# Six of the next head's 48 projection chunks move from the last scan step into the levels of the inverse

## The chip, the cores and the metric

The kernel runs on one core of a Trainium2 chip. The metric is the device time of one execution in microseconds (us), the median of several executions. Five engines run their own instruction streams side by side and wait for each other on semaphores: TensorE (PE; PEld is its weight load), VectorE (DVE), ScalarE (ACT), GpSimd (POOL) and SyncE (SP, which issues the DMA transfers). A profiled execution adds the time of every instruction and the clock that TensorE was granted.

## What is computed

One inference step of a two-layer backbone in fp32. The change lies in layer 1, a gated DeltaNet with 8 heads over 640 tokens (5 tiles of 128) in two directions. For every head:

```python
qkv = jax.nn.silu(depthwise_conv(proj[..., :QKV_DIM], conv_w))
q = l2_norm(...); k = l2_norm(...); v = ...
m = jnp.where(strict, einsum(kb, kc) * decay, 0.0)
tmat = triangular_solve(eye + m, eye)          # the inverse
...
def step(s, xs):                               # the scan over chunks
    v_new = u_i - w_i @ s
    o_i = (q_i * exp(g_i)) @ s + a_i @ v_new
    s = s * exp(g_last) + (k_i * exp(g_last - g_i)).T @ v_new
```

Around it stand layer 0 (attention and a convolution module), two mixture-of-experts stages and norms, which the change doesn't touch.

## The kernel before

All engines' streams are written out by hand, in program order; there is no scheduler. The eight heads follow one another in `heads_pe`, `heads_act`, `heads_dve`, `heads_pool` and `heads_sp`, one loop turn per head `h`. In a turn TensorE does four things for head `h`:

- the **levels of the inverse** (`levels`): the ten 128x128 triangular matrices (5 tiles, 2 directions) are inverted from 32x32 blocks upward. `blocks` issues 20 products of 32x32 per half `g` (L2237). Four levels come first; in each VectorE masks the products (L2651), TensorE multiplies again, VectorE subtracts and transposes (L2658, L2660). Then come products that join 32-blocks to 64 and 64 to 128 (L2266 to L2298), with copies by ScalarE (L2467, L2470, L2474, L2477) and VectorE (L2674, L2677) between them. In level 2 stand `query_products` (L2218) and `query_sums` (L2223);
- the **scan**, steps 0 to 4, both directions: `keys_on_state` (L2307), `solve` (L2313), `queries_on_state` (L2319), `values` (L2324, L2326), with VectorE's residuals (L2593), states (L2599) and outputs (L2615 to L2623) and ScalarE's new values (L2482, L2484) between them;
- for the next head `n = h + 1`: `k_to_tokens` (L2199), `kn_to_features`, `key_products`. ScalarE's key norms (L2436, L2438) and VectorE's `unit_inverses` (L2631 to L2636) and convolutions (L2547, L2550) belong to it;
- the next head's **projection**, in 48 chunks (`project`, L2175): six units of eight chunks, units 0, 2 and 4 with 384 columns a chunk, units 1, 3 and 5 with 256. They are handed out in order by `fill(m)`, which issues the next m chunks wherever it is called. Units alternate between two PSUM banks, and ScalarE empties a unit with `take_unit` (L2404 to L2407), so the first chunk of unit u waits on `hd_cp` until unit u-2 is copied out:

```python
                    if k == 0 and un >= 2:
                        count_wait(pe, "hd_cp", un - 1)
```

In the table of semaphores `hd_cp` is the hardware semaphore `mod_vec_ev`, the name that the order rows below show. ScalarE's stream is in order too: `take_unit(n, 2)` stands behind the key norms of head n and before the new values of step 2. The last turn (h = 7) fills with another projection (`project_z`).

SyncE loads the weights for head h + 2 (`head_weights`, L1956, three transfers of 512 KB) into the slot that head h's weights had: it waits on `hd_pj` for the last chunk of turn h - 1, in which head h was projected.

Of the kernel before, what the change touches and what calls it, by code (L numbers as in the profile page):

```python
# [112 lines left out]
def build_program(nc, I, O):  # L113
    with ExitStack() as ctx:
# [23 lines left out]
        def S(name):  # L138

            name = again.get(name, (name, 0))[0]  # L140
            if name not in sems:
                sems[name] = ctx.enter_context(nc.semaphore(name))
            return sems[name]

        def count_wait(eng, name, n):

            eng.wait_ge(S(name), n + again.get(name, (name, 0))[1])
# [39 lines left out]
        def bank(b, n=512, off=0):  # L187
            return psum[:, b * 512 + off:b * 512 + off + n]
# [1974 lines left out]
        def heads_pe(pe):  # L2163
# [27 lines left out]
            def tile_bank(t):  # L2191
                return bank(3, P) if t == 0 else bank(2, P, (t - 1) * P)
# [21 lines left out]
            def query_products(n):  # L2214
                count_wait(pe, "hd_nt", n + 1)
                count_wait(pe, "hd_silu", 3 * n + 2)
                for t in range(NT):
                    pe.matmul(tile_bank(t), knT[n % 2][:, t, :], qf[n % 2][:, cols(t):cols(t) + P], start=True, stop=True)  # L2218

            def query_sums(n):  # L2220
                count_wait(pe, "hd_sq", n + 1)
                for t in range(NT):
                    m = pe.matmul(bank(3, 1, P + t), qsq[:, cols(t):cols(t) + P], C("ones")[:, 0:1], start=True, stop=True)  # L2223
                m.then_inc(S("hd_kq"), 1)

            def v_to_tokens(n):
                count_wait(pe, "hd_silu", 3 * n + 3)
                count_wait(pe, "hd_at", n + 1)
                for t in range(NT):
                    m = pe.transpose(tile_bank(t), vf[:, cols(t):cols(t) + P], ident)  # L2230
                m.then_inc(S("hd_vT"), 1)

            def blocks(g, b, lhs, rhs):

                for i in range(5):
                    for q in range(4):
                        m = pe.matmul(bank(b, 32, 32 * i)[QD(q), :], lhs(5 * g + i, q), rhs(5 * g + i, q), start=True, stop=True)  # L2237
                return m

            def levels(h, fill):  # L2240
                if h >= 1:
                    count_wait(pe, "hd_o", 10 * h)
                    count_wait(pe, "hd_vn", 18 * h)
                for lev in range(1, 5):
                    for g in range(2):
                        count_wait(pe, "hd_t", 10 * h + 2 * (lev - 1) + g + 1)
                        blocks(g, 4 + g, lambda m, q: NTm[QD(q), m, QD(q)], lambda m, q: TTc[QD(q), m, :]).then_inc(S("hd_nt_t"), 1)
                    if lev == 2:
                        query_products(h)
                    else:  # L2250
                        fill(2 if lev == 1 else 1)
                    for g in range(2):
                        count_wait(pe, "hd_p", 11 * h + 2 * (lev - 1) + g + 1)
                        blocks(g, 6 + g, lambda m, q: UUc[QD(q), m, :], lambda m, q: PPc[QD(q), m, :]).then_inc(S("hd_tp"), 1)
                    if lev == 2:
                        query_sums(h)
                        fill(1)
                    else:
                        fill(2)

                for g in range(2):
                    count_wait(pe, "hd_t", 10 * h + 8 + g + 1)
                    for i in range(5):
                        for b in range(2):
                            o, n = pair(g, b)
                            m = pe.matmul(bank(4 + g, 32, 32 * i)[QD(o), :], NTm[QD(n), 5 * g + i, QD(o)], TTc[QD(n), 5 * g + i, :], start=True, stop=True)  # L2266
                    m.then_inc(S("hd_nt_t"), 1)
                fill(1)
                for g in range(2):
                    count_wait(pe, "hd_p", 11 * h + 8 + g + 1)  # L2270
                    o, n = pair(g, g)
                    for i in range(5):
                        m = pe.matmul(bank(6 + g, 32, 32 * i)[QD(o), :], UUc[QD(o), 5 * g + i, :], PPc[QD(o), 5 * g + i, :], start=True, stop=True)
                    m.then_inc(S("hd_tp"), 1)
                    for i in range(5):
                        for b in range(2):
                            o, n = pair(g, b)
                            m = pe.matmul(bank(4 + g, 32, 32 * i)[QD(n), :], PPc[QD(o), 5 * g + i, :], UUc[QD(o), 5 * g + i, :], start=True, stop=True)
                    m.then_inc(S("hd_ut"), 1)

                v_to_tokens(h)
                fill(1)
                count_wait(pe, "hd_own", 5 * h + 2)
                for g in range(2):
                    count_wait(pe, "hd_u", 7 * h + g + 1)
                    for i in range(5):
                        m = pe.matmul(bank(6 + g, 64, 64 * i)[OUT[g], :], NTm[IN[g], 5 * g + i, OUT[g]], TTp[IN[g], i, :], start=True, stop=True)  # L2287
                    m.then_inc(S("hd_nt_t"), 1)
                fill(2)
                count_wait(pe, "hd_own", 5 * h + 3)  # L2290
                count_wait(pe, "hd_u", 7 * h + 6)
                for g in range(2):
                    if g == 0:
                        count_wait(pe, "hd_p", 11 * h + 11)
                    else:
                        count_wait(pe, "hd_own", 5 * h + 4)
                    for i in range(5):
                        m = pe.matmul(bank(4 + g, 64, 64 * i)[IN[g], :], PP6[OUT[g], i, :], UU[OUT[g], 5 * g + i, OUT[g]], start=True, stop=True)  # L2298
                    m.then_inc(S("hd_ut"), 1)
# [9 lines left out]
            def solve(h, si):  # L2309
                for c, (t, d) in enumerate(STEPS[si]):  # L2310
                    if si > 0:
                        count_wait(pe, "hd_r", 8 * h + 2 * (si - 1) + c + 1)
                    pe.matmul(solved(c, si), UU[:, MAT[(t, d)], :], RR[:, c, :] if si > 0 else vt[h % 2][:, 0, :],  # L2313
                              start=True, stop=True).then_inc(S("hd_tr"), 1)
# [21 lines left out]
            for h in range(H):  # L2336
                n = h + 1
                more = n < H
                chunks = count()

                def fill(m):
                    for _ in range(m):
                        c = next(chunks)
                        if more:
                            project(n, c, c + 1)
                        else:
                            project_z(c, c + 1)

                levels(h, fill)
                fill(1)  # L2350
                count_wait(pe, "hd_u", 7 * (h + 1))
                count_wait(pe, "hd_own", 5 * (h + 1))
                count_wait(pe, "hd_v", h + 1)
                solve(h, 0)
                keys_on_state(h, 1)
                fill(3)
                values(h, 0)
                solve(h, 1)
                fill(3)
                queries_on_state(h, 1)  # L2360
                values(h, 1)
                fill(1)
                if more:
                    k_to_tokens(n)
                fill(1)
                keys_on_state(h, 2)
                fill(2)
                solve(h, 2)
                fill(2)
                queries_on_state(h, 2)  # L2370
                values(h, 2)
                if more:
                    kn_to_features(n)
                fill(2)
                keys_on_state(h, 3)
                fill(2)
                solve(h, 3)
                fill(1)
                if more:
                    key_products(n)  # L2380
                fill(1)
                queries_on_state(h, 3)
                values(h, 3)
                fill(3)
                keys_on_state(h, 4)
                fill(3)
                solve(h, 4)
                fill(3)
                queries_on_state(h, 4)
                values(h, 4)  # L2390
                fill(5)
            barrier(pe, "pe", "heads1")

        def heads_act(act):
# [511 lines left out]
```

## Time and profile before

| | us |
|---|---|
| median of 3 runs | 1571.39 (1569.69 to 1573.22) |
| span of the profiled execution | 1566.2 |
| median less that span | 5.2 |
| TensorE busy in the span | 1435.6 (92%) |
| heads 0 to 6, first level to the next head's first level | 435.85 |

The execution's own time is known only as its span, from the first instruction to the last; the 5.2 us to the median hold what lies around the span and the difference between executions. "Busy" counts a stalled matmul as busy, so a full TensorE still may be slower than it could be. A head is numbered as in the code, 0 to 7, and starts with its first 32x32 product.

### The profile page before, as it was taken

Reading aid. Unit: us, or ns where it says so; the run is one execution under the profiler, and the core shown is the slowest. Engines: PE = TensorE matmul, PEld = TensorE weight load, DVE = VectorE, ACT = ScalarE, POOL = GpSimd, SP = SyncE. Lnnn points to the kernel's source line nnn. Section 1 sums busy time; section 2 is a strip of 40 time slices with the busy share of each in tenths; the row PEclk is TensorE's granted clock in tenths of the full one; section 3 lists DMA queues with packets and bytes.
Section 4 is the critical chain, followed back from the end, with each engine's and each line's share of the span. In section 5 each row is a group of like instructions: output and inputs, shape, how many; then the busy total and the mean of one; then the engine's idle time right before and its main releaser. Section 6 shows DMA issues by size and latency. Waiting matters only on the chain.

```text
span 1566.2 us, 34014 instructions
## 1 busy us (share of the span) xinstructions
PE 1435.6 (92%) x14702; PEld 1013.3 (65%) x14702; DVE 808.9 (52%) x1591; ACT 473.1 (30%) x1061; POOL 202.2 (13%) x201
## 2 busy tenths in 40 slices
PE   4999989999999998779999998898989999999994
PEld 3555567645588886557676776776755445688883
DVE  2477678725533433536565665556635435443432
ACT  3101755403100000554455555544521202000000
POOL 2200020101221211131011011010100002122111
PEclk9999999999999999989899998999999999999998
DMA  9953663142999999530102101201012424999994
GB/s 344 334 178 120 215 225 128 56 163 84 305 343 337 345 341 348 158 106 23 46 25 63 46 22 46 66 22 60 23 42 107 150 83 161 316 344 341 340 292 113
DMA packets 165173, 268.68 MB, mean 172 GB/s; under 512 B 7712, under 2 KB 107304, under 8 KB 164352
## 3 DMA queue, kind: packets, MB, share of 16 engines
q1 hardware_dynamic: 149024, 206.29, 39.0%
q0 software_dynamic: 16000, 60.23, 13.1%
q8 instruction: 116, 1.90, 0.5%
q14 instruction: 33, 0.27, 0.1%
HBM read 237.45 MB, written 36.36 MB: 175 GB/s over the span
## 4 chain that ended last, share of the span: by engine, by line
PE 74%; DVE 10%; issue 5%; ACT 4%; DMA 3%; DVEq 2%; SPq 1%; POOL 0%; ACTq 0%; POOLq 0%
PE psum L1729 14%; PE psum L978 8%; PE psum L2175 8%; PE psum L1740 7%; PE psum L630 5%; PE psum L2237 4%; PE psum L2187 2%; PE psum L338 2%; PE psum L2734 2%; PE psum L528 2%; PE psum L1721 2%; PE psum L994 2%; PE psum L1005 1%; PE psum L1017 1%; DVE modN L2550 1%
## 5 line engine op out<-in xcount | busy, mean ns | idle before, releaser
L2175 PE MATMUL psum<-hT,ring 128*128 128x384 f32 (+1 forms) x736 | 243.1, 455 | 1.3 <-issue 0.7
L2175 PEld LDWEIGHTS psum<-hT,ring 128*128 128x128 f32 x736 | 128.9, 195 | 35.5 <-issue 3.4
L1729 PEld LDWEIGHTS psum<-arena,ring 128*128 128x128 f32 x1152 | 131.1, 192 | 12.3 <-issue 10.3
L1729 PE MATMUL psum<-arena,ring 128*128 128x128 f32 x1152 | 131.9, 275 | 4.7 <-DVE arena L1770 4.7
L1808 DVE TENSOR_TENSOR arena<-arena,psum 128x256 f32<-128x256 f32 x34 | 14.3, 421 | 211.7 <-PE psum L1729 211.7
L787 DVE SCALAR_TENSOR_TENSOR arena<-arena,params_sb 128x655 f32<-128x655 f32 x120 | 106.1, 906 | 6.3 <-issue 0.9
L2237 PEld LDWEIGHTS psum<-arena 32*32 32x32 f32 x5120 | 55.9, 111 | 62.8 <-issue 33.2
L1670 POOL DMA_INDIRECT ysum<-arena,small x34 | 53.9, 1587 | 285.3 <-DVE arena L1778 284.7
L2237 PE MATMUL psum<-arena 32*32 32x32 f32 x5120 | 65.0, 201 | 24.5 <-issue 13.3
L1791 ACT ACTIVATE arena<-psum 128x256 f32<-128x256 f32 x34 | 13.1, 384 | 222.7 <-PE psum L1729 222.7
L630 PE MATMUL psum<-hT,ring 128*128 128x512 f32 (+1 forms) x256 | 72.1, 438 | 0.7 <-ACT modN L458 0.7
L978 PE MATMUL psum<-ring,hT 128*128 128x512 f32 x160 | 70.7, 596 | 1.2 <-ACTq L213 1.2
L978 PE MATMUL psum<-ring,arena 128*128 128x512 f32 x160 | 70.9, 596 | 1.0 <-ACTq L213 1.0
L1770 ACT COPY arena<-psum 128x512 f32<-128x512 f32 x34 | 19.9, 586 | 168.3 <-PE psum L1721 168.3
L1740 PE MATMUL psum<-ring,arena 128*128 128x512 f32 x144 | 65.0, 594 | 1.3 <-DVE arena L1808 1.3
L1729 PEld LDWEIGHTS psum<-arena,hT 128*128 128x128 f32 x512 | 58.4, 192 | 3.8 <-issue 3.8
L1729 PEld LDWEIGHTS psum<-arena 128*128 128x128 f32 x512 | 58.4, 192 | 3.8 <-issue 3.8
L2714 POOL TENSOR_TENSOR arena<-arena,consts_sb 128x640 f32<-128x640 f32 x8 | 10.5, 1318 | 386.1 <-PE psum L2287 384.7
L1740 PE MATMUL psum<-modN,arena 128*128 128x512 f32 x128 | 57.8, 594 | 1.2 <-DVE arena L1808 1.2
L1729 PE MATMUL psum<-arena,hT 128*128 128x128 f32 x512 | 58.5, 275 | 0.0
L1729 PE MATMUL psum<-arena 128*128 128x128 f32 x512 | 58.5, 275 | 0.0
L630 PEld LDWEIGHTS psum<-hT,ring 128*128 128x128 f32 x256 | 38.3, 191 | 30.8 <-issue 30.8
(485 smaller groups left out, 2619.2 us busy)
## 6 DMA issues: line engine op xcount, KB each, us to landing
arena<-in_w_mod SPq DMA_DIRECT2D x18, 1024.0 KB, 5.2
ring<-in_m_w_gate SPq DMA_DIRECT2D x18, 1024.0 KB, 11.8
ring<-in_m_w_up SPq DMA_DIRECT2D x18, 1024.0 KB, 17.4
ring<-in_m_w_down SPq DMA_DIRECT2D x18, 1024.0 KB, 14.8
ring<-in_w_mod SPq DMA_DIRECT2D x17, 1024.0 KB, 5.3
modN<-in_m_w_down SPq DMA_DIRECT2D x16, 1024.0 KB, 16.1
ring<-in_c_w_in SPq DMA_DIRECT2D x24, 512.0 KB, 7.0
arena<-in_m_w_gate SPq DMA_DIRECT2D x8, 1024.0 KB
```

Of the source, the lines that this page charges most:

```text
L338: m = pe.matmul(out[32 * j:32 * j + 2, :], cond[:, k, :], w[:, c0:c0 + P], start=(k == 0), stop=(k == KC - 1))
L528: m = pe.matmul(bank(t, LAT), hT[:, k, tok(t)], ring[:, 0, k * LAT:(k + 1) * LAT], start=(k == 0), stop=(k == KC - 1))
L630: m = pe.matmul(out, ring[:, s, c0:c0 + P], hT[:, k, o:o + n], start=(k == 0), stop=(k == KC - 1))
L787: m = dve.scalar_tensor_tensor(out=acc[:, fc, :], in0=src, scalar=conv_w(fc, k), in1=acc[:, fc, :], op0=ALU.mult, op1=ALU.add)
L978: m = pe.matmul(out_bank(l, n), lhs[:, k, tok(t)], ring[:, OUT_SLOT[l][nb], k * 512:(k + 1) * 512], start=(k == 0), stop=(k == KC - 1))
L994: m = pe.matmul(bank(b, n0), qT[0:QK, h, tok(qt)], kT[0:QK, h, k0 * P:k0 * P + n0], start=True, stop=True)
L1670: pool.indirect_dma_start(out=ysum[l], out_offset=bass.IndirectOffsetOnAxis(ap=idx, axis=0), in_=yb[q], in_offset=None, compute_op=ALU.add ...
L1721: m = pe.transpose(bank(half, P, j * P), xg[s][:, k * P:(k + 1) * P], ident)
L1729: m = pe.matmul(bank((2, 4)[half] + (1, 3)[half] * q, P, f * P), gu_slot[s][:, c0:c0 + P], xgT[:, q, k, :], start=(k == 0), stop=(k == KC ...
L1740: m = pe.matmul(bank(5 + nb), hidT[:, q, k, :], dn_slot[s][:, k * D + nb * 512:k * D + nb * 512 + 512], start=(k == 0), stop=(k == 1))
L2175: m = pe.matmul(bank(un % 2, w), ring[:, s, c0k:c0k + P], hT[:, k, o:o + w], start=(k == 0), stop=(k == KC - 1))
L2237: m = pe.matmul(bank(b, 32, 32 * i)[QD(q), :], lhs(5 * g + i, q), rhs(5 * g + i, q), start=True, stop=True)
```

## The change

`levels` takes a third argument `m`, 1 in heads 0 to 6 and 0 in head 7. It adds one chunk to six of the eight `fill` calls inside the four levels (both of levels 1 and 2, the first of levels 3 and 4). Level 2 had no `fill` after `query_products`; it has one now. At the end of the scan three `fill(3)` become `fill(2)` and the final `fill(5)` becomes `fill(2)`. The chunks keep their order, so every chunk from the third on is issued earlier, by up to six places.

```diff
-            def levels(h, fill):
+            def levels(h, fill, m):
...
                     if lev == 2:
                         query_products(h)
+                        fill(m)
                     else:
-                        fill(2 if lev == 1 else 1)
+                        fill((2 if lev == 1 else 1) + m)
...
                     if lev == 2:
                         query_sums(h)
-                        fill(1)
+                        fill(1 + m)
                     else:
-                        fill(2)
+                        fill(2 + m if lev == 1 else 2)
...
-                levels(h, fill)
+                early = 1 if more else 0
+                levels(h, fill, early)
...
                 values(h, 3)
-                fill(3)
+                fill(3 - early)
                 keys_on_state(h, 4)
-                fill(3)
+                fill(3 - early)
                 solve(h, 4)
-                fill(3)
+                fill(3 - early)
                 queries_on_state(h, 4)
                 values(h, 4)
-                fill(5)
+                fill(5 - 3 * early)
```

TensorE's order at the start of a head, from the last chunks of the turn before to level 2. Before the change:

```order
L2175 MATMUL psum<-hT,ring 128x256 x5
L2237 MATMUL psum<-arena 32x32 x40
L2175 MATMUL psum<-hT,ring 128x384 x2
L2237 MATMUL psum<-arena 32x32 x40
L2218 MATMUL psum<-modN,arena 128x128 x5
L2237 MATMUL psum<-arena 32x32 x40
L2223 MATMUL psum<-consts_sb,junk 128x1 x5
L2175 MATMUL psum<-hT,ring 128x384
```

The same place with the change:

```order
L2175 MATMUL psum<-hT,ring 128x256 x2
L2237 MATMUL psum<-arena 32x32 x40
L2175 MATMUL psum<-hT,ring 128x384 x3
L2237 MATMUL psum<-arena 32x32 x40
L2218 MATMUL psum<-modN,arena 128x128 x5
L2175 MATMUL psum<-hT,ring 128x384
L2237 MATMUL psum<-arena 32x32 x40
L2223 MATMUL psum<-consts_sb,junk 128x1 x5
L2175 MATMUL psum<-hT,ring 128x384
L2175 MATMUL psum<-hT,ring 128x256
```

(Level 1 holds its fill twice, which is shown once.) Three of five chunks have left the stretch ahead of the head; each fill of the levels is longer.

TensorE's order in step 2 of the scan, from the transposes of the next head's keys to the values of step 2, with the semaphores that are waited for. Before:

```order
L2199 MATMUL psum<-consts_sb,modN 128x128 [waits hd_v,cond_ready]
L2175 MATMUL psum<-hT,ring 128x384
L2307 MATMUL psum<-ring,arena 128x128 [waits hd_state] x2
L2175 MATMUL psum<-hT,ring 128x256 [waits mod_vec_ev]
L2313 MATMUL psum<-ring,arena 128x128 [waits hd_r] x2
L2175 MATMUL psum<-hT,ring 128x256 x2
L2319 MATMUL psum<-ring,modN 128x128 [waits hd_o] x2
L2324 MATMUL psum<-ring,arena 128x128 [waits hd_vn]
```

With the change (lines behind `levels` have moved down by one):

```order
L2199 MATMUL psum<-consts_sb,modN 128x128 [waits hd_v,cond_ready]
L2175 MATMUL psum<-hT,ring 128x256
L2308 MATMUL psum<-ring,arena 128x128 [waits hd_state] x2
L2175 MATMUL psum<-hT,ring 128x256 x2
L2314 MATMUL psum<-ring,arena 128x128 [waits hd_r] x2
L2175 MATMUL psum<-hT,ring 128x384 [waits mod_vec_ev]
L2175 MATMUL psum<-hT,ring 128x384
L2320 MATMUL psum<-ring,modN 128x128 [waits hd_o] x2
L2325 MATMUL psum<-ring,arena 128x128 [waits hd_vn]
```

Before, the wait in this piece was that of unit 3 for the copy of unit 1. Now it is that of unit 4 for the copy of unit 2, two chunks ahead of the queries on the state.

TensorE's order at the end of the scan, behind the values of step 3. Before:

```order
L2175 MATMUL psum<-hT,ring 128x384 x3
L2307 MATMUL psum<-ring,arena 128x128 x2
L2313 MATMUL psum<-ring,arena 128x128 x2
L2175 MATMUL psum<-hT,ring 128x256 x3
L2319 MATMUL psum<-ring,hbuf 128x128 x2
L2324 MATMUL psum<-ring,arena 128x128 x2
L2175 MATMUL psum<-hT,ring 128x256 x5
```

With the change:

```order
L2175 MATMUL psum<-hT,ring 128x256 x2
L2308 MATMUL psum<-ring,arena 128x128 x2
L2314 MATMUL psum<-ring,arena 128x128 x2
L2320 MATMUL psum<-ring,hbuf 128x128 x2
L2325 MATMUL psum<-ring,arena 128x128 x2
```

(The chunks between `keys_on_state` and `solve`, three of 384 before and two of 256 now, read like the first row and are left out, as are the later rows of two chunks.) All that is left at the end are narrow chunks, two at each place.

## Rows read from the trace of the kernel before

**Rows 1.** Windows by head: start:end, length, busy PE to POOL, PEclk, DMA; sum

```profile
758.21:822.24 64.03, 59.66 (x1009) 45.79 (x1010) 38.74 (x95) 31.70 (x79) 4.92 (x3) 0.92 0.16 41
...
882.94:943.00 60.06, 55.56 (x1010) 42.90 (x1010) 38.65 (x95) 31.86 (x79) 4.92 (x3) 1.00 0.16 44
...
1007.53:1072.32 64.79, 59.40 (x1010) 45.92 (x1010) 38.58 (x95) 31.76 (x79) 4.92 (x3) 0.92 0.16 41
...
sum 435.85, PE 402.90 PEld 310.57 DVE 270.54 ACT 221.40 POOL 34.45; mean PE 57.56 PEld 44.37 DVE 38.65 ACT 31.63 POOL 4.92
```

**Rows 2.** Chain that ended last, head 2: start us, us, engine and line

```profile
823.15 1.49 PE psum L2175 x4
...
850.71 2.23 DVE modN L2547
...
860.80 1.04 ACT ring L2436 x8
...
879.30 0.89 DVE hbuf L2550
```

**Rows 3.** Timeline of TensorE, head 2: start us, us; idle before in brackets

```profile
859.04 0.81 PE L2175 MATMUL psum<-hT,ring 128*128 128x384 f32 x2
859.69 0.71 PE L2199 MATMUL psum<-consts_sb,modN 128*128 128x128 f32 x5
...
861.33 1.03 PE L2175 MATMUL psum<-hT,ring 128*128 128x256 f32 x4
862.19 0.61 PE L2313 MATMUL psum<-ring,arena 128*128 128x128 f32 x4
...
864.49 0.49 PE L2324 MATMUL psum<-ring,arena 128*128 128x128 f32 x2 [0.29 <-ACT ring L2484]
...
874.41 0.61 PE L2307 MATMUL psum<-ring,arena 128*128 128x128 f32 x4
...
882.94 0.91 PE L2237 MATMUL psum<-arena 32*32 32x32 f32 x80 [1.20 <-DVE arena L2623]
```

**Rows 4.** Timeline of TensorE: rows that end an idle stretch, several heads

```profile
697.87 1.15 PE L2237 MATMUL psum<-arena 32*32 32x32 f32 x80 [2.03 <-DVE arena L2636]
...
707.85 0.37 PE L2237 MATMUL psum<-arena 32*32 32x32 f32 x19 [0.93 <-issue]
...
889.35 0.39 PE L2237 MATMUL psum<-arena 32*32 32x32 f32 x23 [1.06 <-issue]
...
896.69 0.45 PE L2237 MATMUL psum<-arena 32*32 32x32 f32 x32 [0.61 <-issue]
...
1015.90 0.26 PE L2237 MATMUL psum<-arena 32*32 32x32 f32 x1 [2.81 <-issue]
...
1139.94 0.39 PE L2237 MATMUL psum<-arena 32*32 32x32 f32 x23 [1.21 <-issue]
```

**Rows 5.** Windows around a stall of head 2; last columns DMA share, GB/s

```profile
826.90:827.50 0.60, 0.60 (x47) 0.49 (x46) 0.00 (x1) 0.55 (x3) 0.00 (x0) 1.00 1.12 280
827.50:828.90 1.40, 0.00 (x1) 0.00 (x0) 0.32 (x1) 1.39 (x2) 0.00 (x0) 1.00 0.32 75
```

**Rows 6.** Timeline of SyncE, weights for head 5, before head 3 starts

```profile
881.78 2.56 SPq L1956 DMA_DIRECT2D ring<-in_c_w_in  x3
```

**Rows 7.** Timeline of VectorE and ScalarE, head 2

```profile
847.08 0.49 DVE L2674 COPY ring<-psum 64x320 f32<-64x320 f32 x1 [0.46 <-PE psum L2287]
...
863.53 0.38 ACT L2405 COPY modN<-psum 128x256 f32<-128x256 f32 x1
...
874.83 0.61 DVE L2593 SCALAR_TENSOR_TENSOR ring<-psum,small,arena 128x128 f32<-128x128 f32 x2 [1.81 <-PE psum L2307]
```

**Rows 8.** Windows, first level of head 0 and of head 2; PEclk before DMA

```profile
697.87:704.05 6.18, 6.18 (x169) 3.67 (x169) 3.37 (x9) 6.08 (x14) 0.00 (x0) 0.72 0.93 240
822.24:826.90 4.66, 4.66 (x169) 2.96 (x169) 3.16 (x8) 4.62 (x13) 0.00 (x0) 1.00 1.10 279
```

**Rows 9.** The page, costliest groups

```profile
L2237 PE MATMUL psum<-arena 32*32 32x32 f32 x5120 | 65.0, 201 | 24.5 <-issue 13.3
```

## The prediction

> **What bounds the kernel now.** I read the windows by head first [rows 1]. The seven heads 0 to 6 take 435.85 us. Head 3 takes 60.06 us at full clock, with TensorE busy for 55.56; heads 1 and 5 take 64.03 and 64.79 at a mean clock of 0.92. Then the chain that ended last, inside head 2 [rows 2]. It is not one engine's: it runs through TensorE in the levels (the chunks at 823.15 are on it), through ScalarE and VectorE from the joined blocks to the first solve (VectorE's convolution at 850.71), through TensorE to the transposes of the next head's keys, through ScalarE's key norms (860.80), through TensorE again, and through VectorE to the next head (its convolution at 879.30). A chunk costs time where TensorE is on the chain, and is free where another engine is. That is how the change is priced.
>
> The timeline of TensorE gives the price of a chunk: 859.69 - 859.04 = 0.65 us with 384 columns, (862.19 - 861.33)/2 = 0.43 with 256 [rows 3]. The rows that end idle stretches give what can be won: in level 2 of every head TensorE stands still for between 0.93 and 2.81 us with no releaser that the profile knows, and in some heads again later (0.61 in head 3) [rows 4].
>
> **Levels: +2.6 us a head.** Up to the second products of level 4, nine chunks become fifteen. Both hold the eight wide ones of unit 0, so six narrow ones are added, 6 x 0.43 = 2.6. Outside the stalls TensorE has no idle stretch in the levels that the chunks could fill: the first chunks of head 2 start at 823.15 on the chain and last 1.49 us [rows 2], longer than VectorE's mask needs. Bounds: 0 if they hid, 2.6 in full; I take 2.6.
>
> **Join of the blocks: +0.6.** From there to the first solve the chain is ScalarE's and VectorE's. VectorE's copy at L2674 waited 0.46 us for TensorE [rows 7], and three of the slots before it now hold a wide chunk for a narrow one, 3 x 0.22 = 0.65. VectorE runs on from that copy. Bounds: 0, and 0.9 with the fourth slot; I take 0.6.
>
> **First solve to the values of step 2: +0.4.** Four slots before the key transposes turn narrow, which brings the transposes forward by 4 x 0.22 = 0.9. But a new wait stands behind them. Before, the first chunk of unit 4 came after these values; now it stands ahead of the queries on the state and needs ScalarE's copy of unit 2, which stands behind the key norms. That copy ends at 863.53 + 0.38 = 863.91 [rows 7], 4.2 us after the transposes started at 859.69. TensorE gets there after 2.7: the 2.50 to 862.19 less 0.22 for the narrow chunk, and the solve (some 0.45) [rows 3]. So it waits 1.5, then needs two wide chunks (1.3) and the queries (some 0.45), and the values start 6.0 after the transposes instead of 864.49 - 859.69 = 4.8. 1.2 - 0.9 = 0.3, and with the hand-over 0.4. Queued behind this wait are the values, hence VectorE's states and all of step 3. Bounds: -0.9 without the wait, 0.7 if the narrow slots gain half.
>
> **Values of step 2 to the keys on the state of step 4: -0.4.** Four slots turn wide (+0.9), the fill of three wide chunks becomes two narrow ones (1.95 to 0.87, -1.1), and the values wait no more on ScalarE (0.29, of which I count 0.2).
>
> **The tail: 0.** From the keys on the state of step 4 (874.41) to the next head (882.94) are 8.53 us. VectorE waits 1.81 us for that product, starts its residuals at 874.83 [rows 7] and is the chain from there: outputs, first inverses, convolution, outputs. TensorE's chunks there are covered; it even idles 1.20 us at the end [rows 3]. Taking five more chunks out (three wide, eight narrow become six narrow: 5.4 to 2.6 us) gains nothing and makes that idle stretch 4.0 us.
>
> Sum: 2.6 + 0.6 + 0.4 - 0.4 = **3.2 us more in each of seven heads**.
>
> **What goes.** The stall in level 2 ends as the transfer of weights dies down: 280 GB/s just ahead of it, 75 in it [rows 5]. I read it as TensorE's instructions queued behind those weights; the profile names no cause. SyncE issues the weights after the last chunk of the turn, at 881.78, 1.16 us before the head starts [rows 6]. With 2.8 us less of chunks they go 4.0 before it, and two wide chunks bring TensorE to the place 1.3 later: together 4.1, more than the longest stall. So I take the first stall out in heads 0 to 7, and the later ones too, as the products stand less close. A clean head 3 takes 60.06 - 1.06 - 0.61 = 58.4 (59.0 if the later ones stay) [rows 1, 4].
>
> The Trainium skill, page "Runtime: NRT & Kernel Launch", section "Instruction fetch mechanics", says that an engine's instructions stream in by a DMA queue of its own and that crossing a block of 256 is mostly hidden. By that rule the stalls are not the fetch's, earlier weights end none of them, and the time is that of the fourth rival. The stalls of these rows are not hidden, but their cause is not shown either.
>
> **The clock.** Head 0 starts after 2.03 us of idling [rows 4], and its first level has a mean granted clock of 0.72 of 2.4 GHz (part of it at 1.2) and takes 6.18 us against head 2's 4.66 after 1.2 [rows 8]: 1.5 us. With 4.0 us of idling I expect that in heads 1 to 6 too. The slow stretches that followed the stalls go with them: head 5 has 64.79 - 2.81 - 58.4 = 3.6 us of that. Bounds for a start: 0 and 3.6; I take 1.5, the row with the same place.
>
> The Trainium skill, page "TensorE: Matmul & The Clock Gate", section "Why this matters for your kernels", warns against idle gaps between bursts, since the clock falls back to half. That speaks against this change; no row here has an idle stretch of 4 us ahead of the levels.
>
> **Sum.** A head: 58.4 + 3.2 + 1.5 = 63.1. Seven: 441.7, less 435.85 = +5.9. Head 7 loses its stall, -1.2 [rows 4]. **+4.6 us** on the execution whose span is 1566.2. The median of the runs is 1571.39; I add the same there: **1576.0 us**.
>
> **Rivals.**
> 1. The clock doesn't fall at the starts. 6 x 1.5 = 9.1 less: 1567, faster. For it: starts after 1.20 us ran at full clock. Against: 2.03 was enough in head 0. It decides: below some 0.7 us a head for the starts the change breaks even. 0.17.
> 2. The levels have room, because VectorE is later there than I think. 7 x 2.6 less: 1558, faster. Against: TensorE is on the chain there. 0.07.
> 3. The slow clock lasts into level 2, as behind the stalls, 3.6 a start: 6 x 2.1 = 12.6 more, 1589. For it: level 2 is mostly 32x32 products. 0.12.
> 4. The stalls stay, so the change removes nothing: the page's group of 32x32 products has 13.3 us of idling at "issue" [rows 9], so 1576 + 13.3 = 1589. 0.12.
>
> The forecast itself has 0.50, with a range of its own from 1570 (join 0, no cost of the wait) to 1581 (later stalls stay, starts a little dearer); 0.02 is left for the rest. A measurement of this kernel can tell about 0.2% from no change, 3.1 us: faster is below 1568.2 (most of rival 1, rival 2, a little of the forecast: 0.21), the same up to 1574.5 (the lower third of the forecast and the rest of rival 1: 0.20), slower 0.59. The range from 1565 to 1589 leaves out rival 2 and the far halves of 3 and 4.
>
> **What would show it.** In the profile after: TensorE idles about 4 us before each of heads 1 to 7, released by VectorE's outputs; no idle stretch at "issue" in level 2; an idle stretch of about 1.5 us at a wide chunk in step 2, released by ScalarE's copy; the mean clock of heads 1 to 6 alike, between 0.95 and 1; heads of about 63 us, all alike. Wrong would be: heads of 61.6 with a clock of 1.00 (rival 1), stalls still there (rival 4), or no wait in step 2 (then 0.9 to 1.2 us a head are too much).

## The result

| | kernel before | changed kernel |
|---|---|---|
| median, 20 runs each, us | 1570.68 (1564.45 to 1575.14) | 1576.29 (1572.13 to 1580.07) |
| ratio | | 1.0035, 95% interval 1.0024 to 1.0045 |
| profiled execution, span | 1566.2 | 1577.4 |

The change costs 5.6 us, 0.35%. The forecast was 1576.0 with "slower" the likeliest. The two profiled executions lie 11.2 us apart, twice as far as the medians: that of before was near the fast end of its runs, that of the changed kernel near the slow end of its own (1579.60 us as a run). Of the 11.2 us, 6.8 fall into heads 0 to 6, -0.7 into head 7 and the stage behind it, 0.9 ahead of the heads, and 4.2 into the last 390 us, whose code is the same in both (mean clock 0.98 and 0.97).

The windows of the changed kernel, from each head's first 32x32 product to the next head's:

```profile
761.35:824.47 63.12, 57.20 (x1009) 43.74 (x1010) 38.35 (x95) 31.70 (x80) 4.92 (x3) 0.95 0.15 42
824.47:887.48 63.01, 56.41 (x1010) 43.04 (x1010) 38.36 (x95) 31.71 (x80) 4.92 (x3) 0.97 0.15 42
...
sum 442.64, PE 398.01 PEld 304.32 DVE 268.93 ACT 223.23 POOL 34.44; mean PE 56.86 PEld 43.48 DVE 38.42 ACT 31.89 POOL 4.92
```

Where heads of before ran from 60.06 to 64.79 us [rows 1], all are now between 62.58 and 64.09, and the clock between 0.95 and 0.97. The sum grew by 6.8 us (forecast: 5.9).

The timeline of TensorE in head 2 shows each step (lines behind `levels` are one up):

```profile
824.47 0.91 PE L2237 MATMUL psum<-arena 32*32 32x32 f32 x80 [3.90 <-DVE arena L2625]
...
832.11 0.91 PE L2237 MATMUL psum<-arena 32*32 32x32 f32 x80
...
843.41 0.27 PE L2237 MATMUL psum<-arena 32*32 32x32 f32 x9 [0.66 <-issue]
...
845.51 1.34 PE L2175 MATMUL psum<-hT,ring 128*128 128x256 f32 x4
...
859.65 0.75 PE L2314 MATMUL psum<-ring,arena 128*128 128x128 f32 x4 [0.65 <-DVE ring L2595]
...
867.58 1.56 PE L2175 MATMUL psum<-hT,ring 128*128 128x384 f32 x4 [1.38 <-ACT modN L2407]
...
869.42 0.39 PE L2325 MATMUL psum<-ring,arena 128*128 128x128 f32 x2
...
878.95 0.61 PE L2308 MATMUL psum<-ring,arena 128*128 128x128 f32 x4
...
887.48 1.29 PE L2237 MATMUL psum<-arena 32*32 32x32 f32 x80 [3.91 <-DVE arena L2625]
```

Head 2 starts after 3.90 us of idling (1.19 before). Level 2 (from 832.11) has no stall at "issue" any more; one of 0.66 stands in level 4. The new wait of 1.38 us for ScalarE's copy of unit 2 stands ahead of the queries of step 2, and it has that length in all of heads 0 to 6. ScalarE's timeline shows what the copy waits behind:

```profile
865.51 1.28 ACT L2440 ACT_TABLE_LOAD   x1
866.80 0.30 ACT L2440 ACTIVATE small<-small 128x5 f32<-128x5 f32 x1
867.01 0.25 ACT L2406 COPY modN<-psum 128x128 f32<-128x128 f32 x1
867.15 0.38 ACT L2407 COPY modN<-psum 128x256 f32<-128x256 f32 x1
```

Ahead of the copy the key norms switch ScalarE's activation table, 1.28 us, nearly the length of the wait. The switch is not new (it stands at 861.89 in head 2 of before); what is new is that a chunk of TensorE waits for the copy behind it.

The first level of heads 1 and 2, in windows, has the price of the idling:

```profile
761.35:769.93 8.58, 8.58 (x173) 5.11 (x173) 3.16 (x8) 6.51 (x13) 0.00 (x0) 0.64 0.43 104
824.47:832.11 7.64, 7.64 (x172) 4.35 (x172) 3.16 (x8) 6.51 (x13) 0.00 (x0) 0.78 0.50 119
```

Part of these levels runs at the lower of the two clocks (1.2 GHz). Heads 1 to 6 take 8.58, 7.64, 8.62, 7.64, 8.60 and 7.60 us.

On the page, the group of the 32x32 products now idles mostly for VectorE, where "issue" led in [rows 9]:

```profile
L2237 PE MATMUL psum<-arena 32*32 32x32 f32 x5120 | 62.3, 199 | 32.7 <-DVE arena L2625 27.7
```

### The profile page after: what moved, and what is told of

Same layout as the page of the kernel before. It is cut to its first block, busy times and chain, and to the rows that moved or that the text cites. A ratio compares the mean times of both kernels' runs of the same rounds, so it can differ in the third digit from the quotient of the medians.

```text
span 1577.4 us, 34014 instructions
## 1 busy us (share of the span) xinstructions
PE 1434.5 (91%) x14702; PEld 1008.8 (64%) x14702; DVE 806.6 (51%) x1591; ACT 473.4 (30%) x1061; POOL 202.4 (13%) x201
## 4 chain that ended last, share of the span: by engine, by line
PE 80%; DVE 7%; issue 4%; ACT 4%; DMA 3%; DVEq 2%; SPq 1%; POOL 0%; ACTq 0%; POOLq 0%
PE psum L1729 14%; PE psum L2175 12%; PE psum L978 8%; PE psum L1740 7%; PE psum L630 5%; PE psum L2237 4%; PE psum L2187 3%; PE psum L338 3%; PE psum L2736 2%; PE psum L528 2%; PE psum L1721 2%; PE psum L994 2%; PE psum L1442 1%; PE psum L1005 1%; PE psum L1017 1%
## 5 line engine op out<-in xcount | busy, mean ns | idle before, releaser
L2175 PE MATMUL psum<-hT,ring 128*128 128x384 f32 (+1 forms) x736 | 251.5, 466 | 10.3 <-ACT modN L2407 9.7
L1729 PEld LDWEIGHTS psum<-arena 128*128 128x128 f32 x512 | 58.4, 192 | 3.8 <-issue 3.8
L1729 PEld LDWEIGHTS psum<-arena,hT 128*128 128x128 f32 x512 | 58.4, 192 | 3.8 <-issue 3.8
L1740 PE MATMUL psum<-modN,arena 128*128 128x512 f32 x128 | 57.8, 594 | 1.2 <-DVE arena L1808 1.2
```

The costliest lines, as they stand in the source:

```text
L1729: m = pe.matmul(bank((2, 4)[half] + (1, 3)[half] * q, P, f * P), gu_slot[s][:, c0:c0 + P], xgT[:, q, k, :], start=(k == 0), stop=(k == KC ...
L1740: m = pe.matmul(bank(5 + nb), hidT[:, q, k, :], dn_slot[s][:, k * D + nb * 512:k * D + nb * 512 + 512], start=(k == 0), stop=(k == 1))
L2175: m = pe.matmul(bank(un % 2, w), ring[:, s, c0k:c0k + P], hT[:, k, o:o + w], start=(k == 0), stop=(k == KC - 1))
```

## The experiments

The ratios are to the kernel before, run on the same chip: median 1574.27 beside the first four, 1572.79 beside the next three. Heads are heads 0 to 6 of the profiled execution (before 435.85, changed 442.64).

| kernel | median us | ratio (interval) | heads us |
|---|---|---|---|
| e1 changed, key transposes earlier | 1565.69 | 0.9953 (0.9936 to 0.9969) | 429.94 |
| e2 changed, TensorE busy ahead of heads | 1567.32 | 0.9960 (0.9941 to 0.9978) | 432.41 |
| e3 before, weights later | 1551.02 | 0.9851 (0.9834 to 0.9869) | 416.22 |
| e4 changed, weights later | 1576.01 | 1.0023 (1.0007 to 1.0039) | 439.44 |
| e5 = e3, two chunks to the tail | 1546.23 | 0.9836 (0.9804 to 0.9869) | 414.72 |
| e6 = e5 and e1's order, last weights later too | 1541.36 | 0.9801 (0.9775 to 0.9827) | 412.81 |
| e7 = e6 without the two chunks | 1543.82 | 0.9825 (0.9799 to 0.9851) | 408.93 |

The profiled execution was the slowest of its kernel's runs in e3, e5 and e6 and the fastest in e4 and e7, so small differences between their heads can't be read.

**e1: the new wait taken away.** ScalarE gets the keys earlier, so that its copy of unit 2 is done in time:

```diff
                 fill(3)
+                if more:
+                    k_to_tokens(n)
                 queries_on_state(h, 1)
                 values(h, 1)
-                fill(1)
-                if more:
-                    k_to_tokens(n)
-                fill(1)
+                fill(2)
```

> The changed kernel with the transposes of the next head's keys 1.8 us earlier (ahead of the queries on the state of step 1 instead of behind the values of step 1), so that ScalarE's key norms and its copy of unit 2 come earlier. My theory: the new wait of 1.38 us at the first wide chunk of step 2 is on the chain; it goes, and each of seven heads loses 1.2 to 1.4 us, 8 to 10 us in all: 1567 us, ratio to the kernel before some 0.998. Rival: the wait only takes the place of another one further on (the values of step 2 wait for ScalarE anyway): within 2 us of the changed kernel, 1576.

The timeline of TensorE in head 2 of this kernel, at the place of the wait:

```profile
862.71 0.61 PE L2314 MATMUL psum<-ring,arena 128*128 128x128 f32 x4
863.15 1.46 PE L2175 MATMUL psum<-hT,ring 128*128 128x384 f32 x4
```

The chunk follows the solve with no idle time. The heads are 12.7 us shorter, 1.8 each: more than the wait's 1.38. The wait was on the path. Of the 3 us beyond it, the clock holds the most: the first levels of heads 0 to 6 take 53.1 us in this execution and 56.2 in the changed kernel's, though the idling ahead of them is the same (3.90 us in head 2). The earlier keys can't be credited with that: e4, without them, has 53.7.

**e2: the idle stretch filled.** Four products that nobody reads keep TensorE busy ahead of heads 1 to 7:

```diff
                 fill(5 - 3 * early)
+                if more:
+                    count_wait(pe, "hd_nt", n + 1)
+                    for _ in range(4):
+                        pe.matmul(bank(2), ident, consts[:, 0:512], start=True, stop=True)
```

> The changed kernel with four products of 128x512 that nobody reads in the 3.9 us that TensorE idles ahead of heads 1 to 7. They add work and remove nothing. My theory: the clock doesn't fall at the starts any more, and the first level of heads 1 to 7 takes 6.0 us instead of 7.6 to 8.6: 1.7 to 2.6 us a head, 12 to 18 in all: 1561 us. Rival (the slow stretches come from the 32x32 products of the first level and not from the idling before it): no gain, 1576, or a loss where the products delay the start.

Windows of head 2, head 3 and the first level of head 1:

```profile
820.72:882.10 61.38, 58.32 (x1018) 43.99 (x1018) 38.48 (x95) 31.71 (x80) 4.92 (x3) 1.00 0.15 42
882.10:944.28 62.18, 58.37 (x1018) 43.98 (x1018) 38.47 (x95) 31.85 (x80) 4.92 (x3) 1.00 0.16 43
759.37:765.33 5.96, 5.96 (x174) 3.73 (x174) 3.16 (x8) 5.88 (x13) 0.00 (x0) 1.00 0.63 150
```

The first level takes 5.96 us at full clock against 7.64 and 8.58. Over heads 1 to 6 that is 12.9 us, yet all heads together gain 10.2: stalls at "issue" returned in part (4.4 us in heads 0 to 6 against 2.6; 0.24 and 0.32 of them in head 2). The gain is a little below what was expected; the mechanism holds.

**e3 and e4: the weights moved alone.** In e3, TensorE's program is that of before. SyncE issues the weights behind the stores of the states, after the levels; the last turn is left as it was:

```diff
-                if h + 2 < H:
-                    head_weights(h + 2)
-                else:
...
+                if h + 1 == H:
+                    next_weights()
                 for c, name in ((2, "new_sf"), (3, "new_sb")):
                     count_wait(sp, "hd_fin", 2 * h + c - 1)
                     sp.dma_start(O[name][0, 0, h], St[:, c, :]).then_inc(S("hd_states"), 16)
+                if h + 1 < H:
+                    next_weights()
```

> The kernel before with one thing changed: SyncE issues the weights of the head after next behind the stores of the prompt's states, in step 1 of the scan, instead of at the end of the last projection. They then pass while TensorE works through the scan. My theory (the stalls of level 2 are instructions queued behind these weights, and the slow stretches follow from the stalls): the stalls of 0.9 to 2.8 us go in heads 0 to 6 (12 us), the slow stretches of heads 1, 2, 4 and 5 go with them (12 us): 1547 us, ratio 0.985. Rival (the stalls belong to the dense 32x32 products whatever else moves): 1571, no change.

Windows of heads 0 and 2, and of a stall in head 0 (the last two columns are DMA share and GB/s):

```profile
698.58:758.99 60.41, 56.91 (x1010) 43.62 (x1010) 38.94 (x96) 30.99 (x78) 4.92 (x3) 0.97 0.16 44
...
820.13:878.42 58.29, 55.20 (x1009) 42.75 (x1009) 38.44 (x95) 31.56 (x79) 4.92 (x3) 1.00 0.16 45
...
sum 416.22, PE 390.38 PEld 301.66 DVE 270.74 ACT 221.28 POOL 34.41; mean PE 55.77 PEld 43.09 DVE 38.68 ACT 31.61 POOL 4.92
...
707.70:708.70 1.00, 0.07 (x8) 0.07 (x11) 0.51 (x2) 0.12 (x1) 0.00 (x0) 1.00 0.00 0
```

At the places of the first stalls of heads 0 to 6 the same program of TensorE now loses 0.96, 0, 0, 0, 0.53, 0.63 and 0 us, where it lost 0.93, 1.75, 1.42, 1.06, 2.60, 2.81 and 1.61: 2.1 in place of 12.2. All stalls at "issue" in these heads fall less, from 14.8 to 7.6 us: later ones stay, and heads 1, 4 and 5 have new ones (three in head 1, 1.9 us). The heads' slow stretches go too, but for a short one in head 1: 19.6 us less in all. So the weights do lengthen the stalls. But 0.96 us stay in head 0 with no transfer at all. In head 2 the first stall is gone, and the one 128 matmuls behind its place, at the query sums, stays as it was (0.54 us, 0.50 before). The last row of TensorE's timeline of e3 is the counter-test, head 7, whose weights are still sent at the old place; the window of that stall stands behind it, with 285 GB/s:

```profile
708.63 0.37 PE L2242 MATMUL psum<-arena 32*32 32x32 f32 x19 [0.96 <-issue]
...
820.13 0.91 PE L2242 MATMUL psum<-arena 32*32 32x32 f32 x80 [1.19 <-DVE arena L2628]
...
828.82 0.83 PE L2228 MATMUL psum<-consts_sb,junk 128*128 128x1 f32 x7 [0.54 <-issue]
...
832.02 1.14 PE L2242 MATMUL psum<-arena 32*32 32x32 f32 x80
...
837.17 1.13 PE L2180 MATMUL psum<-hT,ring 128*128 128x256 f32 x4
...
1121.14 0.39 PE L2242 MATMUL psum<-arena 32*32 32x32 f32 x23 [2.89 <-issue]
...
1118.30:1121.10 2.80, 0.00 (x0) 0.00 (x0) 0.53 (x2) 0.00 (x0) 0.00 (x0) 1.00 0.77 285
```

e4 is the same edit on the changed kernel.

> The changed kernel with the same later weights. My theory: the first stalls are gone there already, since the weights go earlier, so little is left to win: 0 to 3 us, 1573 to 1576. It then stands some 26 us above the kernel before with later weights, which is the price of the moved chunks by itself (7 x 3.0 for the longer chain and some 7 x 1.5 to 2 less what head 0 has for the clock at the starts, 32 at most). Rival (the change removed no stalls by moving the weights): it gains as much as the kernel before does, some 24 us.

It moves little: the heads lose 3.2 us. Between e4 and e3 only the chunks differ: 23.2 us in the heads, 25.0 in the medians. The stalls at "issue" of heads 0 to 6 differ too, 7.6 us in e3 and 2.2 in e4, so the moved chunks end stalls by themselves as well.

**e5: chunks the other way.** Two chunks in each turn move from behind the values of step 3 to the end of the turn, into the 1.2 us of idling there:

```diff
                 values(h, 3)
-                fill(3)
+                fill(1 if more else 3)
...
                 values(h, 4)
-                fill(5)
+                fill(7 if more else 5)
```

> The kernel before with later weights (e3), and the change's move turned round: two wide chunks go from ahead of the keys on the state of step 4 to the end of the tail (three chunks become one there, the last five become seven, heads 0 to 6). My theory: ahead of that product TensorE is on the chain, in the tail VectorE is: 2 x 0.65 us less in each head and nothing back, as TensorE idled 1.2 us there: 7 x 1.2 = 8 us less than e3, 1543. Rival (chunks cost the same wherever they stand, or the states of step 3 are late then): within 2 us of e3, 1551.

The timeline of TensorE, from the keys on the state of step 4 of head 2 to head 3:

```profile
874.77 0.61 PE L2312 MATMUL psum<-ring,arena 128*128 128x128 f32 x4
...
880.66 3.19 PE L2180 MATMUL psum<-hT,ring 128*128 128x256 f32 x14
883.78 0.91 PE L2242 MATMUL psum<-arena 32*32 32x32 f32 x80
```

The two chunks leave 1.3 us of path, but the tail grows from 8.53 to 9.01 us: the idling is used up and TensorE is the chain there. Net 0.8 a head at best. The median is 4.8 us below e3's, and by the ratios, each to its own runs of the kernel before, only 0.15% (some 2.4 us), with intervals that overlap. That is between forecast and rival: neither is settled.

**e6 and e7: what adds up.** e6 is the kernel before with the weights later in all turns, e5's chunks and e1's order; e7 leaves out e5's chunks.

> e5 with the transposes of the next head's keys earlier as in e1 and with the last weights (second half of the z projection) behind the stores too. My theory: the earlier keys take 0.3 to 0.6 us a head (the 0.29 us wait of the values of step 2 and what the queries wait), 2 to 4 us; head 7 loses the stall of 2.9 us that e3 showed under those weights, down to about 1: 1537 to 1540 us, some 2.2% under the kernel before. Rival: nothing beyond e5, as TensorE is full in step 2: 1543.

> e6 without the move to the tail: later weights, all of them, and earlier keys. My theory: 4 to 6 us under e3 (1545 to 1547) and 8 us above e6. Rival: as e3, 1551.

e6 is the fastest kernel measured, 2.0% under the kernel before and, by the two ratios, some 2.3% under the changed one. It is at 1541.36, just above the range expected. e7 came closer to it than expected; their intervals overlap, so the two chunks of e5 are worth little on top of e1's order.

**e8 and e9: what the remaining stalls are.** Stalls at "issue" that follow one another in a head stand a fixed number of instructions apart. Windows from the end of one to the end of the next, before:

```profile
1080.68:1087.63 6.95, 6.30 (x256) 4.52 (x256) 3.68 (x11) 1.09 (x2) 0.00 (x0) 1.00 0.02 5
1087.63:1091.12 3.49, 3.10 (x128) 1.95 (x128) 1.57 (x4) 0.54 (x2) 0.00 (x0) 1.00 0.02 5
```

and in the changed kernel:

```profile
1094.45:1098.48 4.03, 3.61 (x128) 2.65 (x128) 1.91 (x5) 0.00 (x0) 0.00 (x0) 1.00 0.01 4
```

128 matmuls and 128 weight loads, 256 instructions, or twice that: it is so in 13 of 13 such pairs within one of heads 0 to 6 of these two kernels and e3 (in four of them one matmul record is missing); the two pairs in head 7 stand four times that apart. So e8 puts products that nobody reads ahead of head 0 of e7, half of 256 instructions, and e9 the whole:

```diff
             project(0, 40, 48)
+            for _ in range(32):
+                pe.matmul(bank(4, 32), ident, consts[:, 0:32], start=True, stop=True)
             for h in range(H):
```

(64 in e9; each is two matmuls and two loads.)

> Late weights and early keys, and 32 more products (ident times 32 columns of the constants, which nobody reads) on TensorE just ahead of head 0: 64 matmuls and 64 weight loads, 128 instructions. Theory A, the stalls at issue belong to every 256th instruction of TensorE's stream: each stands 64 matmuls earlier in the program than without the extra products. The rows that end stalls there (19 left of 80 in head 0, 8 and 10 in head 1, 7 of the query sums in head 2, 32 in head 3, 12 and 21 in head 4, 1 and 10 in head 5, 37 in head 6) do not return; a stall that stays among the 32x32 products shows 64 more left of 80 (72, 74, 76, 65), the others fall into the pieces ahead. Theory B, a stall belongs to its place in the kernel (that product, its data or semaphores): the same rows return. Theory C, it comes with time (transfers, refreshes): no pattern. Time by the rows of 128x1 products (0.11 us a matmul): 7 us more less the idle 2 ahead of head 0, 5 us over the kernel without them.

> The same with 64 more products: 128 matmuls and 128 weight loads, 256 instructions. Theory A: the rows that end stalls are those without the extra products (19, 8, 10, 7, 32, 12, 21, 1, 10, 37 left). Theory B: the same rows too. Theory C: no pattern. Time: 14 us more less the idle 2, 12 us over the kernel without them.

Some of TensorE's rows that end stalls, first in e7:

```profile
705.98 0.37 PE L2239 MATMUL psum<-arena 32*32 32x32 f32 x19 [0.99 <-issue]
717.74 0.50 PE L2268 MATMUL psum<-arena 32*32 32x32 f32 x19 [0.19 <-issue]
765.31 0.26 PE L2239 MATMUL psum<-arena 32*32 32x32 f32 x8 [0.60 <-issue]
...
885.43 0.45 PE L2239 MATMUL psum<-arena 32*32 32x32 f32 x32 [0.42 <-issue]
```

then in e9:

```profile
728.39 0.37 PE L2239 MATMUL psum<-arena 32*32 32x32 f32 x19 [0.43 <-issue]
...
739.87 0.50 PE L2268 MATMUL psum<-arena 32*32 32x32 f32 x19 [0.39 <-issue]
787.48 0.26 PE L2239 MATMUL psum<-arena 32*32 32x32 f32 x8 [0.62 <-issue]
...
907.15 0.45 PE L2239 MATMUL psum<-arena 32*32 32x32 f32 x32 [0.43 <-issue]
```

and in e8:

```profile
719.64 0.18 PE L2239 MATMUL psum<-arena 32*32 32x32 f32 x1 [1.08 <-issue]
...
767.61 0.40 PE L2239 MATMUL psum<-arena 32*32 32x32 f32 x25 [0.20 <-issue]
...
845.99 0.33 PE L2239 MATMUL psum<-arena 32*32 32x32 f32 x17 [1.68 <-issue]
...
890.79 0.25 PE L2239 MATMUL psum<-arena 32*32 32x32 f32 x3 [0.71 <-issue]
```

With 256 instructions more, eleven of e7's fourteen stalls are back at the same products (19, 19, 8 and 32 left of their groups, as above). With 128 more, none of the fourteen is, and others stand in their stead. The row at 719.64 is in level 3 of head 0: to the place of e7's row at 717.74 it is 192 matmuls, one and a half times 128. Counted from the first matmul recorded in the execution, with the 64 extra ones, that is number 5394 in e8 against 5522 in e7, 128 apart: one grid. On it the stalls at 6542, 8582 and 9346 stand in both kernels. So a stall belongs to every 256th instruction of TensorE's stream (theory A), not to a place in the kernel (B) or to time (C). The counts that theory A foretold for e8 (72, 74, 76, 65 left) did not come: those four boundaries do not stall in e8, and others on the grid do. The count tells where a stall can stand, not which boundary stalls. Both were single runs (1556.13 and 1561.69 us), longer by their extra products, and are not compared in time.

## Why the prediction was right

The steps of the path were right, and the time with them, though that it came so close was luck: four terms were off for a head (path -0.3, clean head -0.6, clock +0.6, stalls +0.4 us) and offset one another. The medians moved by 5.6 us for a forecast of 4.6. Of the profiled 11.2 us, 6.8 fall into the seven heads (forecast 5.9) and -0.7 into head 7 and the stage behind it (forecast -1.2).

**Levels: forecast +2.6, measured 2.2.** Head 2 takes 845.51 - 824.47 = 21.04 us to the second products of level 4; less 0.66 of stall and 7.64 - 5.96 = 1.68 of clock, 18.70. The chunk order of before without the weights in its way (e3, head 2) takes 837.17 - 820.13 = 17.04, less a stall of 0.54, 16.50. That head of e3 still has slow rows (80 products in 1.14 us at 832.02, 0.91 elsewhere), so 2.2 is rather too low, and the chunks hide little or nothing; rival 2 falls.

**Join +0.6, first solve to values +0.4, values to keys on state 4 -0.4.** Two more rows of the kernel before, from TensorE's timeline, give the bounds of the pieces:

```profile
841.68 1.13 PE L2175 MATMUL psum<-hT,ring 128*128 128x256 f32 x4
...
855.18 0.75 PE L2313 MATMUL psum<-ring,arena 128*128 128x128 f32 x4 [0.43 <-DVE ring L2593]
```

The join took 13.50 and takes 14.14 (+0.64). From the solve to the values 9.31 became 9.77 (+0.46), with the wait at 1.38 for a forecast of 1.5; e1 shows that wait on the path. From there 9.92 became 9.53 (-0.39).

**Tail: 0.** 887.48 - 878.95 is 8.53 us, as before to the hundredth, with 3.9 us of idling for a forecast of 4.0. The five chunks fewer there bought nothing. Path in all: 2.2 + 0.64 + 0.46 - 0.39 = 2.9 a head, forecast 3.2.

**The clock: forecast 1.5 a head, measured 2.1.** It fell at the start of every head (rival 1 falls): against 5.96 us, the first level took 1.6 us longer in head 0, 1.6 to 1.7 in heads 2, 4 and 6 and 2.6 to 2.7 in heads 1, 3 and 5. The one row with such a start was too short for three of them, and it was one execution: in e7 head 0 starts after the same 2.03 us of idling, at a granted clock of 1.00, with 4.66 us for the first level (6.1 to 6.2 in before, e3, e5 and e6, whose TensorE has the same program there):

```profile
697.46:702.12 4.66, 4.66 (x169) 2.96 (x169) 3.35 (x9) 4.58 (x13) 0.00 (x0) 1.00 0.02 4
```

Nor do 1.7 and 2.6 belong to certain heads: in e1 and e4, after the same idling of 3.9 to 4.1 us, heads 1 to 6 lose between 1.3 and 2.5 us, in another order. The slow clock did not go on as rival 3 had it: in level 2 the 80 products take 0.91 us again (832.11). The Trainium skill, page "TensorE: Matmul & The Clock Gate", section "Why this matters for your kernels", warns against idle gaps between bursts; the trace agrees, with 3.9 us of idling and 0.64 to 0.78 behind it.

**The stalls: forecast 0 left, measured 0.4 a head.** Those in level 2 went in heads 0 to 6 (rival 4 falls), with the weights issued 3.9 us ahead of the head (820.60), but 0.29, 0.66, 0.41, 0.82 and 0.42 us stand elsewhere, and 0.37 in head 7. The step that failed is "I read it as TensorE's instructions queued behind those weights" as the whole cause: a stall at a 256-instruction boundary needs no weights (e3, head 0), and the weights lengthen it (e3, heads 4, 5 and 7). The Trainium skill's page "Runtime: NRT & Kernel Launch", section "Instruction fetch mechanics", has the 256; the trace agrees with that, but not with its "mostly hidden" among the 32x32 products. The inference drawn from it in the forecast, that the stalls are then not the fetch's, goes with those two words.

**The clean head: forecast 58.4, measured 57.8.** e3's heads 2 and 3 take 58.29 - 0.54 and 58.10 - 0.32. Head 3 of before, the base of the forecast, was not as clean as the two gaps taken off told: a third of 0.16 us stands at 904.20, and stalls inside rows count as busy (80 products in 1.23 us at 900.03, 0.91 elsewhere). By measured terms a head is 57.8 + 2.9 + 2.1 + 0.4 = 63.2, as the windows give (442.64 / 7).

**Where the gain went.** Over seven heads at 57.8, the kernel before lost 435.85 - 404.6 = 31.3 us to stalls and slow clock. The changed kernel keeps 2.6 of that as stalls and 1.6 for the clock at head 0's start: it won back some 27, and paid 20 for chunks on the path and 13 for the clock at the starts of heads 1 to 6. That the weights are sent earlier, which its edits don't mention, is the source of the larger part: in e3 sending them at another time wins 19.6 alone and pays nothing. With the weights sent late in both kernels the moved chunks cost 23.2 us (e4 against e3), with the weights at the end of the turn 6.8, so some 16 of the 27 (by the medians, 25.0 and 5.6, some 19) hang on the weights' time. The rest goes with the chunks alone; whether because the fills are longer or because other products come to stand at the 256-instruction boundaries is not separated.

## What to carry to other kernels

Price a moved piece of work by the engine that the chain runs through at both places: here it left a stretch where VectorE was the chain and came to one where TensorE was. Then look at what else a shorter stretch releases (here the next weights) and try that alone: weights sent at another time were worth 1.5%, where the change cost 0.35%. An idle stretch ahead of dense small products is not harmless; about 4 us of it cost 1.3 to 2.7 us of clock behind it in the changed kernel, e1 and e4.

## What the hardware showed

TensorE stood still for 0.2 to 1.7 us at some boundaries of 256 instructions, most of them among small products, with a DMA share of 0.00 in all 32 stalls of e7 and e8, and for up to 2.9 us with a transfer of 285 GB/s under way (e3, head 7). The longest without a transfer is that of 1.68 us in head 2 of e8:

```profile
844.35:845.95 1.60, 0.00 (x0) 0.00 (x0) 0.49 (x2) 0.00 (x0) 0.00 (x0) 1.00 0.00 0
```

That the boundary is where the next block of its instructions is awaited would follow from that section of the Trainium skill ("Runtime: NRT & Kernel Launch"); the profile shows the spacing, not what is awaited. Why only some boundaries stall is open, and laying each boundary behind long chunks was not tried.
